# A gather-bound decoder layer: u rows lead by eight, a selection spread over the gathers, half of the last sums on VectorE

## The chip, the cores and the metric

The kernel runs on one core of one Trainium2 chip. The metric is the device time of one execution in microseconds; three runs of the kernel before gave 2003.03 us as the median (2002.46 to 2005.53). Engines are named as in the profile: PE (TensorE), PEld (its weight loads), DVE (VectorE), ACT (ScalarE), POOL (GpSimd), SP (SyncE, which only issues transfers here).

## The reference

One decoder layer over 256 tokens of width 2048: a mixing part (short convolution and mLSTM), a retrieval part (PEER), a gated input embedding, a last RMSNorm. The change touches the retrieval part:

```
q      = (xn @ wq) -> 8 heads x 2 halves x 128
scores = q . sub_keys                     (128 keys a half)
s_top, i_top = top 16 of each half;  cand = all 256 sums;  best 16 of them
idx    = i_top[0]*128 + i_top[1];    gate = softmax(best)
a[k]   = u_tab[idx[k]] . xn;         w = gelu(a) * gate
out    = sum over heads and k of w[k] * v_tab[idx[k]]
```

Each token so picks 8 x 16 = 128 rows of u_tab and as many of v_tab. A row is 2048 numbers, 8 KB. Everything is float32.

## The kernel before, in words

Tokens stand on the 128 partitions, so there are two token tiles. A **slot** is one choice of one tile: 2 tiles x 128 slots = 256 slots (SLOTS_ALL). For a slot, GpSimd gathers one row of u per partition (1 MB, `gather_u`, line 390), VectorE takes the dot product of the gathered rows with xn (`dot_product`, line 1300), ScalarE applies GELU to four slots at once (`group`, line 899), VectorE writes a diagonal matrix of the weights (`diagonal`, line 1311), GpSimd gathers the slot's row of v (`gather_v`, line 399), and TensorE multiplies the diagonal with it, four banks of 512 columns that gather the sum in PSUM (`add_rows`, line 678). There are G = 4 buffers of u rows, 4 of v rows and 4 diagonals. `gather_u(k)` waits for dot product k - 4, `gather_v(k)` and `diagonal(k)` wait for TensorE's slot k - 4.

The order on each engine is written out by hand. GpSimd first runs the subtractions `make_lo` that split the weights of the dense blocks in a high and a low part (line 381); after the last but one quarter's it issues u gathers 0 to 3, then quarters 0 to 2 of the last wq block, u 4 and 5, the last quarter, u 6 to 11, and then for each slot k `gather_v(k)` and `gather_u(k + 12)`. VectorE chooses the experts of heads in **pairs** (`choose`, 20 parts; pair 0 and pair 1 in front, the six others one part a slot, 21 slots apart), takes dot products 0 to 7, scales the exponentials of the first two pairs (`over_sum`), and then for each slot k takes dot product k + 8, diagonal k and the part of `choose` that falls to k. ScalarE converts the high parts (line 768), drains the last wq block (lines 866, 872), takes exponentials (`exp_gates`, line 882) and then the groups' GELU.

Tile 0's sum is normalised and transposed while tile 1 is gathered (slots 132 to 152), and the first four half blocks of the gate weights are multiplied ahead of time for tile 0: ScalarE converts them at slots 139 and 147, GpSimd subtracts at 150 and 158 (`PLE_EARLY`), and TensorE does all four in one go after slot 159 (lines 482 to 486). After slot 255, VectorE copies tile 1's four banks (line 1346), and normalisation, transposes and the gate blocks follow.

The lines that set this order before the change:

```python
            for k in range(SLOTS_ALL):
                gather_v(k)
                if k + U_AHEAD < SLOTS_ALL:
                    gather_u(k + U_AHEAD)
```

Of the kernel before, what the change touches and what calls it, by code (L numbers as in the profile page):

```python
# [59 lines left out]
U_AHEAD = 12  # L60
PLE_EARLY = (150, 158)
DOTS_AHEAD = 8
# [4 lines left out]
def choosing(k):  # L67

    pair, part = 2 + k // (PARTS + 1), k % (PARTS + 1)
    return (pair, part) if pair < PAIRS and part < PARTS else (None, None)  # L70
# [23 lines left out]
def build(nc, x, p, g_mix, w_in, conv_w, gate_b, g_mlstm, w_out, g_ffn, wq, keys, u_tab, v_tab,  # L94
          g_ple, w_gate, w_proj, g_final, out):
    ctx = ExitStack()
    with ctx:
# [66 lines left out]
        v_diag = [tri, last_row, mask[:, :], ones[:, :]]  # L164
        dots = sb("dots", [P, SLOTS_ALL])
# [48 lines left out]
        gate_inv = sb("gate_inv", [P, TT * PH])  # L214
        act_out = scores0[:, 0, 0:2, :].rearrange("p a n -> p (a n)")
# [64 lines left out]
        diag_ready = sem("diag_ready")  # L280
        peer_out = sem("peer_out")
# [26 lines left out]
        def _(sp):  # L308
# [33 lines left out]
            sp.wait_ge(v_used, G + TT * SLOTS)  # L342
            sp.dma_start(wp, w_proj.rearrange("(k p) n -> p k n", p=P)).then_inc(wp_in, 16)
# [13 lines left out]
        def _(pool):  # L357
# [18 lines left out]
            def make_lo(n, slot):  # L376

                for part in range(HALVES):
                    buffer = (HALVES * slot + part) % SPLIT
                    pool.wait_ge(hi_ready, n * HALVES + (part + 1))  # L380
                    pool.tensor_tensor(w_lo[buffer][:, :, :], raw[slot][:, part * KH:(part + 1) * KH, :],  # L381
                                       w_hi[buffer][:, :, :].bitcast(F32), ALU.subtract).then_inc(lo_ready, 1)
# [12 lines left out]
            def gather_v(k):  # L395

                pool.wait_ge(v_used, k + 1)
                pool.sem_inc(passed_p, 1)
                pool.indirect_dma_start(  # L399
                    out=v_rows[k % G], out_offset=None, in_=v_tab[:, :],  # L400
                    in_offset=bass.IndirectOffsetOnAxis(ap=expert[:, k:k + 1], axis=0),
                ).then_inc(v_in[k % G], 16)
# [6 lines left out]
            for k in range(0, 4):  # L409
                gather_u(k)  # L410
            for j in range(RING - 1):
                make_lo((PLE0 - 1) * RING + j, j)
            for k in range(4, 6):
                gather_u(k)
            make_lo((PLE0 - 1) * RING + 3, 3)
            for k in range(6, U_AHEAD):
                gather_u(k)
            pool.wait_ge(lo_ready, HALVES * RING * (PLE0 + 1))
            for k in range(SLOTS_ALL):
                gather_v(k)  # L420
                if k + U_AHEAD < SLOTS_ALL:
                    gather_u(k + U_AHEAD)
                if k in PLE_EARLY:
                    make_lo(PLE0 * RING + PLE_EARLY.index(k), PLE_EARLY.index(k))

# [8 lines left out]
        def _(pe):  # L434
# [234 lines left out]
            def add_rows(t, first, last):  # L669

                with pe.Fori(first, last) as i:
                    for par in range(2):
                        g = i * 2 + par
                        for s in range(G):
                            pe.wait_ge(v_in[s], g * 16 + 16)
                            pe.wait_ge(diag_ready, g * G + (s + 1))
                            for n in range(4):
                                last_mm = nc.tensor.matmul(ps[4 * t + n][:, :], v_diag[s],  # L678
                                                           v_rows[s][:, n * NB:(n + 1) * NB],
                                                           start=False, stop=True, skip_group_check=True)  # L680
                            last_mm.then_inc(v_used, 1)

            pe.wait_ge(scores_out, 6)
            for t in range(TT):
# [3 lines left out]
                if t == 0:  # L688
                    add_rows(0, 0, GROUPS // 2)
                else:  # L690
                    add_rows(1, GROUPS // 2, GROUPS // 2 + 2)
                    transpose_norm(2, (0,))
                    add_rows(1, GROUPS // 2 + 2, GROUPS // 2 + 4)
                    pe.wait_ge(xT_v, 2 * 8 + 4)
                    for j in range(SPLIT):
                        wait_half(0, PLE0, j)
                        token_half(0, 0, j, j // HALVES)
                    add_rows(1, GROUPS // 2 + 4, GROUPS)
# [25 lines left out]
        def _(act):  # L724
# [183 lines left out]
            exp_gates(1)  # L908
            group(0)
            group(1)  # L910
            for k in range(SLOTS_ALL):
# [7 lines left out]
                if k == SLOTS + 11:  # L919
                    hi_quarters(PLE0 * RING, PLE0 * RING + 1)  # L920
                if k == SLOTS + 15:
                    transposes_hi(2, range(4))
                if k == SLOTS + 19:
                    hi_quarters(PLE0 * RING + 1, PLE0 * RING + 2)
# [31 lines left out]
        def _(dve):  # L956
# [356 lines left out]

            dve.wait_ge(consts, 5)
            dve.wait_ge(pool_c, 5)
            for pair in range(2):
                dve.wait_ge(scores_out, 2 + (pair + 1))
                dve.sem_inc(passed_v, 1)
                for part in range(PARTS):
                    choose(pair, part)  # L1320
            for k in range(DOTS_AHEAD):
                dot_product(k)
            over_sum(0, 2)
            dve.wait_ge(scores_out, 2 + BLOCKS_WQ)
            for k in range(SLOTS_ALL):
                if k + DOTS_AHEAD < SLOTS_ALL:
                    dot_product(k + DOTS_AHEAD)
                diagonal(k)
                pair, part = choosing(k)
# [12 lines left out]
                if SLOTS + 20 <= k < SLOTS + 24:  # L1342
                    transposes_lo(2, (k - SLOTS - 20,))
            dve.wait_ge(v_used, G + SLOTS_ALL)
            for n in range(4):
                v.tensor_copy(h[:, 1, n * NB:(n + 1) * NB], ps[4 + n][:, :]).then_inc(peer_out, 1)
            dve.wait_ge(peer_out, 8)
# [48 lines left out]
```

## Time and profile before

| what | before |
|---|---|
| median of three runs | 2003.03 us |
| profiled execution | 2001.32 us |
| its span, first to last instruction | 1999.6 us |
| granted TensorE clock, mean | 0.984 |
| busy: PE, DVE, ACT, POOL | 1617.8, 960.3, 338.9, 1039.0 us |
| DMA queue of the gathers | 536.90 MB, 65.0% of 16 engines |

The page's picture in 40 slices (50 us each) reads from left to right: the mixing part and the dense blocks fill slices 1 to 12, the gathers slices 12 to 37, the gate blocks the rest. The DMA digit is the mean busy share of the 16 DMA engines, in tenths.

```profile
DMA  7545454454559999999999999999999999999752
GB/s 273 187 162 185 135 190 169 153 206 138 172 210 403 421 421 422 421 422 422 422 421 422 418 422 422 422 422 406 400 423 422 421 422 422 422 422 380 275 204 84
```

A busy share is an average; what a change is worth is read from the stage it lies in and from the wait that ends last there.

### The profile page before, as it was taken

How to read it: one execution, taken by the hardware profiler on the slowest of the kernel's cores; microseconds unless marked ns; L12 is line 12 of the kernel's file. 1: busy time of each engine (PE TensorE's matmuls, PEld its weight loads, DVE VectorE, ACT ScalarE, POOL GpSimd, SP SyncE). 2: the span in 40 equal slices, each digit the busy share in tenths (PEclk: the TensorE clock that was granted, in tenths of full speed). 3: DMA queues.
4: the chain of work that ended last, by engine and by line, in shares of the span. 5: the costliest groups of instructions: out<-in, count | busy, mean ns of one | idle time of the engine just before them, and what ended most of it. 6: DMA issues, size and time to landing. Idle time of an engine off the chain costs nothing.

```text
span 1999.6 us, 17549 instructions
## 1 busy us (share of the span) xinstructions
PE 1617.8 (81%) x6271; PEld 974.8 (49%) x6271; DVE 960.3 (48%) x1503; ACT 338.9 (17%) x493; POOL 1039.0 (52%) x734
## 2 busy tenths in 40 slices
PE   7999999898976777777777777877877777777898
PEld 7988899787962222222222222332322222223476
DVE  3021511702687666666666565556555555554212
ACT  5334533344420000000000000010000000000144
POOL 5878688685766333343333343446633334333185
PEclk9999999898988999999999899999999999999999
DMA  7545454454559999999999999999999999999752
GB/s 273 187 162 185 135 190 169 153 206 138 172 210 403 421 421 422 421 422 422 422 421 422 418 422 422 422 422 406 400 423 422 421 422 422 422 422 380 275 204 84
DMA packets 133595, 659.05 MB, mean 330 GB/s; under 512 B 12300, under 2 KB 12580, under 8 KB 66980
## 3 DMA queue, kind: packets, MB, share of 16 engines
q0 software_dynamic: 73728, 536.90, 65.0%
q1 hardware_dynamic: 59668, 120.94, 17.5%
q8 instruction: 28, 0.46, 0.1%
q10 hardware_dynamic: 144, 0.52, 0.1%
q14 instruction: 27, 0.22, 0.0%
HBM read 656.23 MB, written 2.10 MB: 329 GB/s over the span
## 4 chain that ended last, share of the span: by engine, by line
DMA 41%; PE 38%; DVE 10%; issue 7%; POOL 2%; ACT 1%; DVEq 0%; POOLq 0%
DMA big<-in_peer_u,expert 39%; PE ps L678 11%; DVE big L1300 5%; PE ps L469 4%; PE ps L473 4%; PE ps L471 4%; PE ps L482 4%; PE ps L486 4%; PE ps L484 4%; DMA big<-in_peer_v,expert 3%; POOL big L399 1%; DVE pos_a L1260 1%; PE ps L708 1%; POOL big L390 1%; DVE big L1155 0%
## 5 line engine op out<-in xcount | busy, mean ns | idle before, releaser
L1300 DVE CUSTOM_DVE_ANT_0 big<-big,xn 128x2048 f32<-128x2048 f32 x256 | 597.2, 2334 | 510.1 <-DMA big<-in_peer_u,expert 510.1
L678 PE MATMUL ps<-big,mix_consts 128*128 128x512 f32 x1024 | 476.8, 610 | 166.9 <-DVE mix_consts L1311 65.1
L399 POOL DMA_INDIRECT big<-in_peer_v,expert x256 | 268.5, 1049 | 659.9 <-PE ps L678 638.1
L678 PEld LDWEIGHTS ps<-big,mix_consts 128*128 128x128 f32 x1024 | 187.2, 192 | 454.8 <-issue 223.0
L390 POOL DMA_INDIRECT big<-in_peer_u,expert x256 | 266.0, 1039 | 100.3 <-issue 85.1
L381 POOL TENSOR_TENSOR w_lo<-big,w_hi 128x1024 fp32r<-128x1024 f32 x104 | 253.8, 2447 | 119.1 <-ACT w_hi L768 119.0
L678 PE MATMUL ps<-big,mask 128*128 128x512 f32 x512 | 237.8, 608 | 80.9 <-DVE mix_consts L1311 67.0
L678 PE MATMUL ps<-big,ones 128*128 128x512 f32 x512 | 237.8, 607 | 77.8 <-DVE mask L1311 73.2
L381 POOL TENSOR_TENSOR w_lo<-raw,w_hi 128x1024 fp32r<-128x1024 f32 x104 | 249.1, 2404 | 63.9 <-ACT w_hi L768 63.8
L469 PE MATMUL ps<-xT_hi,w_lo 128*128 128x256 f32 x896 | 256.0, 286 | 11.8 <-POOL w_lo L381 8.8
L473 PE MATMUL ps<-xT_hi,w_hi 128*128 128x256 f32 x896 | 255.0, 285 | 0.0
L471 PE MATMUL ps<-xT_lo,w_hi 128*128 128x256 f32 x896 | 255.0, 285 | 0.0
L899 ACT ACTIVATE scores<-dots 128x4 f32<-128x4 f32 x64 | 13.2, 206 | 1165.5 <-DVE dots L1300 1165.5
L678 PEld LDWEIGHTS ps<-big,mask 128*128 128x128 f32 x512 | 92.9, 191 | 225.2 <-DVE mix_consts L1311 130.3
L678 PEld LDWEIGHTS ps<-big,ones 128*128 128x128 f32 x512 | 92.9, 191 | 222.0 <-DVE mask L1311 126.0
L469 PEld LDWEIGHTS ps<-xT_hi,w_lo 128*128 128x128 f32 x896 | 173.6, 194 | 12.9 <-POOL w_lo L381 9.1
L471 PEld LDWEIGHTS ps<-xT_lo,w_hi 128*128 128x128 f32 x896 | 173.6, 194 | 0.0
L473 PEld LDWEIGHTS ps<-xT_hi,w_hi 128*128 128x128 f32 x896 | 173.5, 194 | 0.0
L482 PE MATMUL ps<-w_hi,xT_lo 128*128 128x512 f32 x384 | 153.9, 401 | 6.1 <-DVE xT_lo L1166 4.0
L484 PE MATMUL ps<-w_lo,xT_hi 128*128 128x512 f32 x384 | 150.9, 393 | 0.0
L486 PE MATMUL ps<-w_hi,xT_hi 128*128 128x512 f32 x384 | 150.8, 393 | 0.0
L768 ACT ACTIVATE w_hi<-big 128x1024 fp32r<-128x1024 f32 x104 | 109.9, 1059 | 179.6 <-PE ps L473 97.9
(186 smaller groups left out, 1013.6 us busy)
## 6 DMA issues: line engine op xcount, KB each, us to landing
raw<-in_w_in SPq DMA_DIRECT2D x28, 1024.0 KB, 4.9
big<-in_w_in SPq DMA_DIRECT2D x28, 1024.0 KB, 5.0
raw<-in_w_out SPq DMA_DIRECT2D x8, 1024.0 KB, 5.0
big<-in_w_out SPq DMA_DIRECT2D x8, 1024.0 KB, 5.0
raw<-in_peer_wq SPq DMA_DIRECT2D x8, 1024.0 KB, 5.0
big<-in_peer_wq SPq DMA_DIRECT2D x8, 1024.0 KB, 5.1
raw<-in_ple_w_gate SPq DMA_DIRECT2D x8, 1024.0 KB, 9.1
big<-in_ple_w_gate SPq DMA_DIRECT2D x8, 1024.0 KB, 5.0
```

Source lines behind the costliest of these rows:

```text
L381: pool.tensor_tensor(w_lo[buffer][:, :, :], raw[slot][:, part * KH:(part + 1) * KH, :], w_hi[buffer][:, :, :].bitcast(F32), ALU.subtract). ...
L390: pool.indirect_dma_start(out=u_rows[k % G], out_offset=None, in_=u_tab[:, :], in_offset=bass.IndirectOffsetOnAxis(ap=expert[:, k:k + 1], ...
L399: pool.indirect_dma_start(out=v_rows[k % G], out_offset=None, in_=v_tab[:, :], in_offset=bass.IndirectOffsetOnAxis(ap=expert[:, k:k + 1], ...
L469: nc.tensor.matmul(out_c, lo[:, k, c * P:(c + 1) * P], xT_hi[:, kk, :], start=(kk == 0 and c % 2 == 0), stop=False)
L471: nc.tensor.matmul(out_c, hi[:, k, c * P:(c + 1) * P], xT_lo[:, kk, :], start=False, stop=False)
L473: last = nc.tensor.matmul(out_c, hi[:, k, c * P:(c + 1) * P], xT_hi[:, kk, :], start=False, stop=(kk == KT - 1 and c % 2 == 1))
L482: nc.tensor.matmul(ps[2 * b + t][:, :], xT_lo[:, kk, t * P:(t + 1) * P], hi[:, k, :], start=(j == 0 and k == 0), stop=False)
L484: nc.tensor.matmul(ps[2 * b + t][:, :], xT_hi[:, kk, t * P:(t + 1) * P], lo[:, k, :], start=False, stop=False)
L486: last = nc.tensor.matmul(ps[2 * b + t][:, :], xT_hi[:, kk, t * P:(t + 1) * P], hi[:, k, :], start=False, stop=(j == HALVES * RING - 1 and ...
L678: last_mm = nc.tensor.matmul(ps[4 * t + n][:, :], v_diag[s], v_rows[s][:, n * NB:(n + 1) * NB], start=False, stop=True, skip_group_check=True)
L768: nc.scalar.activation(w_hi[(HALVES * slot + part) % SPLIT][:, :, :], raw[slot][:, part * KH:(part + 1) * KH, :], ACT.Copy).then_inc(hi_re ...
L1300: v.tensor_tensor_reduce(out=u_rows[k % G], in0=u_rows[k % G], in1=xn[:, k // SLOTS, :], scale=1.0, scalar=0.0, op0=ALU.mult, op1=ALU.add, ...
```

## The change

u leads v by 8 slots instead of 12 and the dot products lead by 4 instead of 8. VectorE chooses pair 0 and five parts of pair 1 in front; part 5 of pair 1 comes at slot 0, and from there one part a slot without a free slot between pairs. GpSimd's order at the start is two u gathers, quarter 0 of the last wq block, two u gathers, quarters 1 to 3, u 4 to 7. The early gate halves are subtracted one at a time at slots 148, 152, 158 and 164, and TensorE multiplies them one at a time, ahead of slots 160, 164, 168 and 172. TensorE's loops take four slots a turn instead of eight. In the last twelve slots TensorE sums two banks, and VectorE sums the other 1024 columns in SBUF (`add_row`, three slots behind its diagonal); GpSimd's v gathers and SyncE's last loads wait for these sums too (`v_added`), and VectorE adds them to the banks when it empties them.

```diff
-U_AHEAD = 12
-PLE_EARLY = (150, 158)
-DOTS_AHEAD = 8
+U_AHEAD = 8
+DOTS_AHEAD = 4
+FIRST_PARTS = 5
+PLE_EARLY = {148: 0, 152: 1, 158: 2, 164: 3}
+BY_VECTOR = SLOTS_ALL - 12
...
-    pair, part = 2 + k // (PARTS + 1), k % (PARTS + 1)
-    return (pair, part) if pair < PAIRS and part < PARTS else (None, None)
+    at = k + FIRST_PARTS
+    pair, part = 1 + at // PARTS, at % PARTS
+    return (pair, part) if pair < PAIRS else (None, None)
...
             sp.wait_ge(v_used, G + TT * SLOTS)
+            sp.wait_ge(v_added, SLOTS_ALL - BY_VECTOR)
...
                 pool.wait_ge(v_used, k + 1)
+                if k - G >= BY_VECTOR:
+                    pool.wait_ge(v_added, k - G - BY_VECTOR + 1)
...
-            for k in range(0, 4):
+            for k in range(0, 2):
                 gather_u(k)
-            for j in range(RING - 1):
+            make_lo((PLE0 - 1) * RING, 0)
+            for k in range(2, 4):
+                gather_u(k)
+            for j in range(1, RING):
                 make_lo((PLE0 - 1) * RING + j, j)
-            for k in range(4, 6):
-                gather_u(k)
-            make_lo((PLE0 - 1) * RING + 3, 3)
-            for k in range(6, U_AHEAD):
+            for k in range(4, U_AHEAD):
                 gather_u(k)
...
                 if k in PLE_EARLY:
-                    make_lo(PLE0 * RING + PLE_EARLY.index(k), PLE_EARLY.index(k))
+                    half = PLE_EARLY[k]
+                    make_lo(PLE0 * RING + half // HALVES, half // HALVES, (half % HALVES,))
...
-                    for par in range(2):
-                        g = i * 2 + par
+                    for par in range(1):
+                        g = i + par
...
-                            for n in range(4):
+                            for n in range(banks):
...
                     for j in range(SPLIT):
                         wait_half(0, PLE0, j)
                         token_half(0, 0, j, j // HALVES)
-                    add_rows(1, GROUPS // 2 + 4, GROUPS)
+                        add_rows(1, GROUPS + 8 + j, GROUPS + 9 + j)
+                    add_rows(1, GROUPS + 8 + SPLIT, BY_VECTOR // G)
+                    add_rows(1, BY_VECTOR // G, TT * GROUPS, 2)
...
             exp_gates(0)
-            exp_gates(1)
             group(0)
-            group(1)
...
-                    hi_quarters(PLE0 * RING, PLE0 * RING + 1)
+                    hi_quarters(PLE0 * RING, PLE0 * RING + 2)
...
-                if k == SLOTS + 19:
-                    hi_quarters(PLE0 * RING + 1, PLE0 * RING + 2)
...
+            def add_row(k):
+
+                row = v_rows[k % G][:, 2 * NB:4 * NB]
+                if k % G == 0 or k == BY_VECTOR:
+                    if k > BY_VECTOR:
+                        dve.wait_ge(v_added, k - BY_VECTOR)
+                    step.done(v.tensor_tensor(w_now[:, :], act_out[:, k:k + G], gate[:, k:k + G], ALU.mult))
+                    step.wait()
+                dve.wait_ge(v_in[k % G], k // G * 16 + 16)
+                if k == BY_VECTOR:
+                    v.tensor_scalar(v_sum, row, w_now[:, k % G:k % G + 1], None, ALU.mult).then_inc(v_added, 1)
+                else:
+                    dve.wait_ge(v_added, k - BY_VECTOR)
+                    v.scalar_tensor_tensor(out=v_sum, in0=row, scalar=w_now[:, k % G:k % G + 1], in1=v_sum,
+                                           op0=ALU.mult, op1=ALU.add).then_inc(v_added, 1)
...
-                for part in range(PARTS):
+                for part in range(FIRST_PARTS if pair else PARTS):
                     choose(pair, part)
...
-            over_sum(0, 2)
+            over_sum(0, 1)
...
                 diagonal(k)
+                if k >= BY_VECTOR + 3:
+                    add_row(k - 3)
...
+            for k in range(SLOTS_ALL - 3, SLOTS_ALL):
+                add_row(k)
             dve.wait_ge(v_used, G + SLOTS_ALL)
-            for n in range(4):
+            for n in range(2):
                 v.tensor_copy(h[:, 1, n * NB:(n + 1) * NB], ps[4 + n][:, :]).then_inc(peer_out, 1)
+            dve.wait_ge(v_added, SLOTS_ALL - BY_VECTOR)
+            for n in range(2, 4):
+                v.tensor_tensor(h[:, 1, n * NB:(n + 1) * NB], ps[4 + n][:, :], v_sum[:, (n - 2) * NB:(n - 1) * NB],
+                                ALU.add).then_inc(peer_out, 1)
```

## Rows read from the trace of the kernel before

**Rows 1.** Windows of the gathers: window, length, busy (instructions) by engine, PEclk, DMA, GB/s

```profile
544.00:632.00 88.00, 60.09 (x348) 46.73 (x347) 72.88 (x121) 17.38 (x30) 62.58 (x36) 0.86 0.69 271
1350.00:1450.00 100.00, 77.48 (x183) 33.11 (x182) 59.88 (x63) 1.02 (x5) 64.32 (x44) 1.00 0.99 403
1450.00:1750.00 300.00, 222.40 (x483) 86.53 (x482) 154.03 (x181) 3.08 (x15) 117.01 (x120) 1.00 1.01 422
1842.70:1884.00 41.30, 41.30 (x96) 18.12 (x96) 2.77 (x8) 1.53 (x2) 8.01 (x9) 1.00 0.65 231
```

**Rows 2.** Chain of waits, end of the gathers: start us, us, what

```profile
1823.65 16.41 DMA big<-in_peer_u,expert
...
1842.67 41.48 PE ps L678 x96
```

**Rows 3.** Windows of the start of the gathers

```profile
564.00:568.00 4.00, 4.00 (x36) 4.00 (x35) 3.90 (x9) 1.71 (x2) 1.45 (x1) 1.00 0.00 0
...
572.00:576.00 4.00, 1.07 (x9) 0.86 (x8) 4.00 (x5) 0.00 (x0) 2.22 (x1) 0.93 0.00 0
```

**Rows 4.** Timeline of GpSimd, start: start, us, what [idle before, releaser]

```profile
546.07 1.45 POOL L390 DMA_INDIRECT big<-in_peer_u,expert  x1 [0.17 <-issue]
...
551.28 9.47 POOL L381 TENSOR_TENSOR w_lo<-raw,w_hi 128x1024 fp32r<-128x1024 f32 x4
560.72 4.73 POOL L381 TENSOR_TENSOR w_lo<-big,w_hi 128x1024 fp32r<-128x1024 f32 x2
573.55 2.22 POOL L390 DMA_INDIRECT big<-in_peer_u,expert  x1 [8.10 <-DVE dots L1300]
...
578.00 7.97 POOL L381 TENSOR_TENSOR w_lo<-big,w_hi 128x1024 fp32r<-128x1024 f32 x2
```

**Rows 5.** Timeline of VectorE, start of the gathers

```profile
551.60 13.89 DVE L1260 TENSOR_SCALAR pos_a<-pos 128x32 uint32<-128x32 uint32 x1
...
583.65 4.46 DVE L1300 CUSTOM_DVE_ANT_0 big<-big,xn 128x2048 f32<-128x2048 f32 x1
```

**Rows 6.** Timeline of ScalarE, start of the gathers

```profile
564.53 1.06 ACT L768 ACTIVATE w_hi<-big 128x1024 fp32r<-128x1024 f32 x1 [1.85 <-PE ps L473]
567.35 1.06 ACT L768 ACTIVATE w_hi<-big 128x1024 fp32r<-128x1024 f32 x1 [1.76 <-PE ps L473]
589.49 1.09 ACT L866 ACTIVATE big<-ps 128x512 f32<-128x512 f32 x2 [21.08 <-PE ps L473]
...
595.42 0.29 ACT L882 ACTIVATE gate<-gate,neg_top 128x16 f32<-128x16 f32 x1
```

**Rows 7.** Timeline of TensorE, start of the gathers

```profile
581.63 0.58 PE L469 MATMUL ps<-xT_hi,w_lo 128*128 128x256 f32 x1 [8.56 <-POOL w_lo L381]
```

**Rows 8.** Timeline of GpSimd round slot 150

```profile
1358.49 4.64 POOL L381 TENSOR_TENSOR w_lo<-raw,w_hi 128x1024 fp32r<-128x1024 f32 x2
1363.30 2.83 POOL L399 DMA_INDIRECT big<-in_peer_v,expert  x1 [0.16 <-issue]
```

**Rows 9.** Timeline of TensorE, the early half blocks and the last slots

```profile
1420.71 0.79 PE L482 MATMUL ps<-w_hi,xT_lo 128*128 128x512 f32 x1
...
1426.60 7.03 PE L678 MATMUL ps<-big,mix_consts 128*128 128x512 f32 x16
...
1870.23 7.03 PE L678 MATMUL ps<-big,mix_consts 128*128 128x512 f32 x16
```

**Rows 10.** Timeline of GpSimd, the last v gather

```profile
1871.21 0.94 POOL L399 DMA_INDIRECT big<-in_peer_v,expert  x1 [2.49 <-PE ps L678]
```

**Rows 11.** The gathered rows from 1840 us on, by their index tile

```profile
DMA to landing us min/median/max: 5.3/5.5/8.0
```

**Rows 12.** Line 978: times, duration ns min/median/max, first and last start, forms

```profile
L978 DVE SCALAR_TENSOR_TENSOR xn<-h,rstd,scores x4: 1277/1282/1285, 1302.6 to 1889.5; 128x1024 f32<-128x1024 f32 x4
```

**Rows 13.** Timeline of VectorE, a dot product's end

```profile
1781.69 0.08 DVE L1300 DVE_READ_ACCUMULATOR2_ANT dots<- 128x1 f32 x1
```

**Rows 14.** Timeline of ScalarE, a group's GELU

```profile
1781.81 0.20 ACT L899 ACTIVATE scores<-dots 128x4 f32<-128x4 f32 x1 [19.71 <-DVE dots L1300]
```

More of the change, by code:

```diff
@@ L164, in build @@
         v_diag = [tri, last_row, mask[:, :], ones[:, :]]
+        v_sum = tmp[:, 0:2 * NB]
         dots = sb("dots", [P, SLOTS_ALL])
@@ L214, in build @@
         gate_inv = sb("gate_inv", [P, TT * PH])
+        w_now = sb("w_now", [P, G])
         act_out = scores0[:, 0, 0:2, :].rearrange("p a n -> p (a n)")
@@ L280, in build @@
         diag_ready = sem("diag_ready")
+        v_added = sem("v_added")
         peer_out = sem("peer_out")
@@ L374, in _, with make_lo @@
                       allow_small_or_imprecise_dtypes=True).then_inc(consts, 1)
-            def make_lo(n, slot):
-                for part in range(HALVES):
+            def make_lo(n, slot, parts=range(HALVES)):
+                for part in parts:
                     buffer = (HALVES * slot + part) % SPLIT
@@ L666, in _, with add_rows @@
             pe.sem_inc(v_used, G)
-            def add_rows(t, first, last):
+            def add_rows(t, first, last, banks=4):
                 with pe.Fori(first, last) as i:
-                    for par in range(2):
-                        g = i * 2 + par
+                    for par in range(1):
+                        g = i + par
                         for s in range(G):
@@ L688, in _ @@
                 if t == 0:
-                    add_rows(0, 0, GROUPS // 2)
+                    add_rows(0, 0, GROUPS)
                 else:
-                    add_rows(1, GROUPS // 2, GROUPS // 2 + 2)
+                    add_rows(1, GROUPS, GROUPS + 4)
                     transpose_norm(2, (0,))
-                    add_rows(1, GROUPS // 2 + 2, GROUPS // 2 + 4)
+                    add_rows(1, GROUPS + 4, GROUPS + 8)
                     pe.wait_ge(xT_v, 2 * 8 + 4)
```

## The prediction

> **What bounds the kernel now.** I read the page's slices first. For some 1200 us the transfers run near 422 GB/s with the 16 DMA engines full, while no compute engine is, so in the gathers a row is priced by its bytes: 1,048,576 B / 422 GB/s = 2.485 us, a u and v pair 4.97 us [rows 1]. TensorE needs less than that for a pair, so nothing inside the stretch shortens it; what can be won lies where the DMA engines aren't full. The windows show three such places. Ahead of the steady stretch, 544 to 632 us, the rate is 271 GB/s; round 1350 to 1450 us it is 403; and in the last 41 us it is 231 [rows 1]. The chain of waits names who holds the last one: 96 matmul records of the weighted sum in 41.48 us, back to back [rows 2]. Twelve v rows are left when the last u row has landed, and TensorE takes 41.48 / 12 = 3.46 us a row, over the 2.485 us of a transfer.
>
> **The head.** Before, VectorE chooses all of pairs 0 and 1 ahead of the first dot product. GpSimd has issued four u gathers from 546.07 us and can issue no fifth until a dot product frees a buffer, at 573.55 [rows 4]; at 564 to 568 the DMA engines move nothing [rows 3]. Of this wait 13.89 us is one small VectorE instruction [rows 5] that stands behind six subtractions of GpSimd [rows 4]. The blocked gather also stands ahead of the last weight quarter's subtractions (578.00) on GpSimd [rows 4]; TensorE, which had run out at 573.07 [rows 3], waits 8.56 us for them [rows 7]. ScalarE then drains the last block at 589.49 and has done the exponentials of pair 0 at 595.7 [rows 6].
>
> The change does five parts of pair 1 and moves the other fifteen into slots 0 to 14. They are late only from gather u 32, which GpSimd reaches at slot 24: ten slots, 50 us, of room; pair p is done at slot 20p - 6 and wanted at 32p - 8, so the room grows. All subtractions now precede the fifth gather, and none waits for a dot product. From 573.07 TensorE has two halves left; a half lasts 2.82 us (ScalarE's conversions at 564.53 and 567.35, each released by one [rows 6]), so the block ends at 578.7 and ScalarE starts 10.5 us sooner, at 579. What is late next is the exponentials: dot product 4 now stands behind them (the sum over pair 0 precedes the slot loop). They end 6.2 us after ScalarE's start, at 585.2; 0.4 for the sum and 2.3 for dot product 4, and u 8 is issued at 588 and moves from 590, allowing some 2 us for issue and descriptors. Nine rows (u 0 to 7, v 0) are through by then, if their own issues keep up. Measured as a start at full rate this is 590 - 9 x 2.485 = 567.6. Before, 88 us at 271 GB/s are 22.7 rows, a start of 632 - 22.7 x 2.485 = 575.6 [rows 1]. That is 8 us.
>
> It is the upper side. Dot products 0 to 3 now fall among the subtractions, and the rows show the two engines in each other's way: a dot product beside a subtraction lasted 4.46 instead of 2.29 [rows 5]. But GpSimd also kept VectorE out through six subtractions on end, 13.89 us [rows 4, 5], so it need not give a turn to each dot product. One turn of 2.2 us lost ahead of the last subtraction, and a ramp of issues at some 3.5 us a slot, cost about 3 us together. I take **5 us**; bounds 0 (all four dot products get in between, 4 x 2.2 = 9 us, and the 10.5 is nearly gone) and 9.
>
> The Trainium skill, SBUF — State Buffer, section "SBUF: two separate sides", speaks against the change here: VectorE and GpSimd take one shared port pair by turns, a VectorE instruction with two SBUF inputs too, and whichever starts first holds it for its whole instruction. By that rule each dot product that finds GpSimd between two instructions goes first, the head gives about 0, and that is rival 1 below; the 13.89 us show the lock, but held by GpSimd from one instruction to the next.
>
> **The middle.** A pair of subtractions at slot 150 (and one at 158) took GpSimd 4.64 us, and the gather issue behind it 2.83 instead of about 0.95 [rows 8]; four early half blocks in a row held TensorE for 1426.60 - 1420.71 = 5.9 us [rows 9]. Loss: (1 - 403/422) x 100 = 4.5 us [rows 1]. The same work in four pieces of 2.3 us on GpSimd and 1.5 us on TensorE fits mostly into the idle 1.3 us of TensorE's slots and the queue of rows under way. I take **3 us** back; bounds 4.5 and, if four pieces lose 1.9 each, -3.
>
> **The tail.** u ahead by eight leaves eight v rows, not twelve, behind the last u. With the same start at full rate the last u lands four rows later, 4 x 2.485 = 9.9 us, since four more v rows went ahead of it. TensorE takes two banks of the last twelve rows, 1.73 us; VectorE takes 1024 columns in one instruction, whose form is in the trace at 1282 ns [rows 12], beside a diagonal of 0.35: 1.63 us. Both are under 2.485. A buffer goes round in 1.73 us of TensorE, 1.0 to the next issue (1870.23 to 1871.21 [rows 9, 10]) and 5.3 from issue to landing when little is queued [rows 11]: 8.0 us for four rows, 2.0 each. So the transfers bind, 2.485 a row.
>
> VectorE's sum can stand in the way of a gather's issue, as dot products do: one lasted 2.83 instead of about 0.95 [rows 8], 1.9 more. That makes a round of 9.9 us, 2.5 a row, just at the limit.
>
> I take 2.6 a row. The old tail is 1884.15 - 1840.06 = 44.1 us from the last u's landing [rows 2]. The new one is 8 x 2.6 + 1.9 (last two banks or last sum) = 22.7, later by 9.9: **11.4 us** won. Bounds: issues held twice over make a round of 8.0 + 2 x 1.9 = 11.8 us, 2.95 a row, 44.1 - 9.9 - 8 x 2.95 - 3 = 7 us won (3 for the end). On the other side 16, if the last rows profit from bytes moved early (1842.7 to 1884 moved 41.3 us x 231 GB/s, 9.1 rows, though twelve were summed: 12.4 us at 2.485 a row, and half of the three rows' 7.5).
>
> **Edits at nothing.** Two more weight conversions at slot 139 (some 2 us) lie in ScalarE's idle of over 15 us between groups (one lasts 1.06 [rows 6]). The two closing copies become additions of the same width. TensorE's loop of four slots instead of eight has twice the turns; the old tail crosses such a turn without idle time [rows 1, 2], and a slot has 1.3 us to hide it. New waits on GpSimd are for sums that end before TensorE's half does. If that cover goes, the tail's upper bound is the price. After the last v nothing is different.
>
> **Sum.** 5 + 3 + 11.4 = 19.4 us. The profiled execution lasted 2001.32 (span 1999.6 and 1.7 around it): 1981.9. The runs' median is 2003.03, 1.7 above the profiled one: **1983.6 us**.
>
> **Rivals.**
> 1. *The head and the middle give nothing* (17%). VectorE and GpSimd hold each other up so that the last subtraction comes as late as before, and the four pieces cost what the two did. For it: 4.46 for 2.29 [rows 5]. Against it: the subtractions no longer wait for 573.55. Only the tail pays: 2003.0 - 11.4 = 1991.6.
> 2. *All gaps close* (11%). Head 8, middle 4.5, tail 16: 1974.5. For it: the low rates of those windows [rows 1]. Against it: the head's wait partly changes hands, to the exponentials, and a late last piece of a row can't be hidden.
> 3. *Slower: the GELU stands on the path* (5%). Dot products lead by four, so a group's GELU is asked for in the slot just before its first diagonal, not five slots ahead. ScalarE ends it some 0.3 us after the fourth dot product (from 1781.69, where VectorE reads the sum out, to 1782.01 [rows 13, 14]), and the next dot product, one slot of 4.97 us on, covers it; diagonals also lead TensorE by three slots, 15 us. It decides if this cover is not there: 63 groups that each wait 0.6 us (0.3 for the GELU, as much again until VectorE goes on) cost 38 us, 1983.6 + 38 = 2022. Against it: TensorE's slots start on landings, and ScalarE's other work near a group is under 5 us.
> 4. *No change* (4%). All three places give their lower bounds, 0 - 3 + 7 = 4 us: 1999. For it: each bound has its row. Against it: they have nothing in common but the shared turns of VectorE and GpSimd.
>
> **How the numbers follow.** The forecast has 63%, its own range 1977 to 1991. The 8-in-10 range takes in rival 1 and most of rival 2: 1975 to 1994. A measurement of this kernel can't tell less than 0.2% (4 us) from no change. Forecast and rivals 1 and 2 are faster: 0.91; rival 4: 0.04; rival 3: 0.05.
>
> **What would show it.** Right: the last weight subtraction ends near 572 to 576 and ScalarE drains the last block near 579 to 582, not 589.5; the windows at 1350 to 1450 stand near 415; after the last u landing there are eight v rows at about 2.6 us, the matmuls of the last rows separated by idle time that a v landing ends. Wrong: TensorE or VectorE back to back there; GpSimd issues of over 2 us in most of the last rows; diagonals that wait for GELU; a head that still ends at 603 with its first v gather.

## The result and the profile after

The changed kernel took 1984.26 us (median of four runs, 1984.09 to 1984.83) against 2004.28 for the kernel before on the same occasion: a ratio of 0.99, 95% interval 0.9887 to 0.9912. The forecast was 1983.6. The profiled execution lasted 1984.83 us, span 1983.1, against 2001.32 and 1999.6. Two later measurements of the same kernel gave 1987.13 and 1988.14 (ratios 0.9914 and 0.992), so one or two microseconds between kernels can't be read from medians. They are read below from the traces, from the first u gather to the first closing instruction on tile 1's sums.

The page's slices of the changed kernel (40 of 50 us each):

```profile
GB/s 272 185 155 191 128 191 172 168 193 140 177 236 392 421 422 421 422 421 422 421 422 420 419 422 422 422 421 422 399 422 422 421 422 422 422 422 421 318 199 85
```

Windows of the changed kernel (window, length, busy and instructions of PE, PEld, DVE, ACT, POOL, PEclk, DMA, GB/s); the first three answer to [rows 1]:

```profile
544.00:632.00 88.00, 71.87 (x383) 50.77 (x382) 60.65 (x87) 20.67 (x32) 68.14 (x39) 0.94 0.77 296
1350.00:1450.00 100.00, 77.28 (x178) 32.14 (x178) 54.35 (x61) 1.03 (x5) 58.78 (x43) 1.00 1.00 410
1450.00:1750.00 300.00, 225.22 (x488) 88.04 (x486) 154.51 (x181) 3.08 (x15) 119.12 (x120) 0.99 1.01 422
...
547.48:637.48 90.00, 72.60 (x362) 49.02 (x362) 61.65 (x74) 19.27 (x32) 67.65 (x39) 0.94 0.81 313
1327.48:1467.48 140.00, 108.61 (x249) 44.77 (x248) 79.53 (x88) 2.15 (x10) 80.34 (x60) 1.00 1.00 413
1844.08:1867.60 23.52, 16.94 (x32) 6.21 (x32) 14.08 (x17) 1.78 (x3) 7.95 (x5) 0.93 0.70 264
```

The same stretches of the kernel before, counted from its own first u gather (546.07):

```profile
546.07:636.07 90.00, 61.51 (x337) 45.89 (x336) 73.57 (x113) 16.61 (x30) 61.94 (x36) 0.87 0.72 284
1326.07:1466.07 140.00, 109.21 (x264) 46.77 (x264) 80.96 (x89) 5.27 (x13) 79.69 (x60) 1.00 1.00 409
1840.09:1884.17 44.08, 42.80 (x100) 18.42 (x98) 5.33 (x12) 1.78 (x3) 8.47 (x9) 1.00 0.65 235
```

Read them as an account. The steady rate is 422 in both. The head moves 313 instead of 284 GB/s in its 90 us: 90 x 29 / 422 = 6.2 us won. The middle moves 413 instead of 409: 140 x 4 / 422 = 1.3. The tail lasts 23.52 instead of 44.08 us but begins four rows later (9.9): 10.6 won. The sum is 18.1; from the first u gather to the close the traces give 1338.10 - 1320.12 = 17.98. What follows the close lasts 115.4 to 115.5 us in both, and the first u gather came 1.4 us later (547.48), so 16.5 us remain in the spans.

The chain of waits at the end (start us, us, what) has changed hands: where 41.48 us of TensorE stood [rows 2], it now runs through transfers of v, one slot of TensorE and GpSimd's issues.

```profile
1829.63 16.75 DMA big<-in_peer_v,expert
1846.38 0.27 DVE ones L1319
...
1846.66 3.62 PE ps L688 x4
...
1851.11 0.96 POOL big L408
...
1856.86 8.61 DMA big<-in_peer_v,expert
...
1865.59 1.99 PE ps L688 x4
```

### The profile page after: what moved, and what is told of

Its sections match the earlier page's. It is cut to its first block, busy times and chain, and to the rows that moved or that the text cites. A ratio compares the mean times of both kernels' runs of the same rounds, so it can differ in the third digit from the quotient of the medians.

```text
span 1983.1 us, 17550 instructions
## 1 busy us (share of the span) xinstructions
PE 1607.1 (81%) x6223; PEld 965.6 (49%) x6223; DVE 968.5 (49%) x1520; ACT 341.2 (17%) x495; POOL 1054.3 (53%) x734
## 3 DMA queue, kind: packets, MB, share of 16 engines
q1 hardware_dynamic: 59668, 120.94, 18.1%
## 4 chain that ended last, share of the span: by engine, by line
DMA 43%; PE 40%; DVE 7%; issue 6%; POOL 2%; ACT 1%; SPq 1%; DVEq 0%; POOLq 0%; ACTq 0%
DMA big<-in_peer_u,expert 37%; PE ps L688 9%; DMA big<-in_peer_v,expert 6%; PE ps L479 5%; PE ps L483 5%; PE ps L481 5%; DVE big L1308 4%; PE ps L492 4%; PE ps L494 4%; PE ps L496 4%; POOL big L408 1%; PE ps L720 1%; DVE big L1163 0%; DMA big<-in_peer_keys 0%; DVE xn L986 0%
## 5 line engine op out<-in xcount | busy, mean ns | idle before, releaser
L1308 DVE CUSTOM_DVE_ANT_0 big<-big,xn 128x2048 f32<-128x2048 f32 x256 | 606.6, 2370 | 508.1 <-DMA big<-in_peer_u,expert 508.0
L408 POOL DMA_INDIRECT big<-in_peer_v,expert x256 | 277.7, 1085 | 637.7 <-PE ps L688 610.8
L688 PE MATMUL ps<-big,mix_consts 128*128 128x512 f32 x1000 | 469.8, 613 | 159.1 <-DVE ones L1319 67.9
L688 PEld LDWEIGHTS ps<-big,mix_consts 128*128 128x128 f32 x1000 | 182.6, 192 | 442.4 <-issue 203.2
L397 POOL DMA_INDIRECT big<-in_peer_u,expert x256 | 275.4, 1076 | 91.2 <-issue 86.4
```

Of the source, the lines that this page charges most:

```text
L397: pool.indirect_dma_start(out=u_rows[k % G], out_offset=None, in_=u_tab[:, :], in_offset=bass.IndirectOffsetOnAxis(ap=expert[:, k:k + 1], ...
L408: pool.indirect_dma_start(out=v_rows[k % G], out_offset=None, in_=v_tab[:, :], in_offset=bass.IndirectOffsetOnAxis(ap=expert[:, k:k + 1], ...
L688: last_mm = nc.tensor.matmul(ps[4 * t + n][:, :], v_diag[s], v_rows[s][:, n * NB:(n + 1) * NB], start=False, stop=True, skip_group_check=True)
L1308: v.tensor_tensor_reduce(out=u_rows[k % G], in0=u_rows[k % G], in1=xn[:, k // SLOTS, :], scale=1.0, scalar=0.0, op0=ALU.mult, op1=ALU.add, ...
```

## The experiments

The main theory: the head is won by GpSimd's order alone, the middle by the four pieces, the tail by VectorE's half sums, and they add. Rivals: the spread selection gives the head; the lead by eight gives the tail.

**Pair 1 in one go (whole_pair1).** All of pair 1 is chosen ahead of the dot products, as before; GpSimd's new order stays.

```
-FIRST_PARTS = 5
+FIRST_PARTS = 20
...
+            exp_gates(1)
             group(0)
...
-            over_sum(0, 1)
+            over_sum(0, 2)
```

> The changed kernel with pair 1 chosen whole ahead of the first dot product again (all else of the change kept, GpSimd's new order too). Theory A, that three places pay separately and the head pays 5 us because both the reordered subtractions and the early dot products feed it: the fifth u gather, at 572.6 in the changed kernel, has to wait for dot product 0 behind all of pair 1, to about 580, and u 8 moves from 590 to about 593: +3 to +5 us, 1987 to 1989. Rival B, that only GpSimd's order pays, since u 8 waits for the exponentials of pair 0 (586.5) anyway: 1984 to 1985.

Measured: 1985.0 us (1984.17 to 1986.28), ratio 0.9907 (0.9892 to 0.9922); 1317.41 us from the first u gather to the close, 2.7 less than the changed kernel (1.5 of it in the tail, for the reason given there). GpSimd's timeline (start, us, what, idle before and its releaser) and the first 90 us:

```profile
565.17 9.93 POOL L388 TENSOR_TENSOR w_lo<-big,w_hi 128x1024 fp32r<-128x1024 f32 x4
579.61 2.22 POOL L397 DMA_INDIRECT big<-in_peer_u,expert  x1 [4.52 <-DVE dots L1309]
...
593.24 0.93 POOL L397 DMA_INDIRECT big<-in_peer_u,expert  x1 [4.51 <-DVE dots L1309]
```

```profile
550.17:640.17 90.00, 71.10 (x364) 48.63 (x364) 74.35 (x130) 17.95 (x32) 61.14 (x40) 0.96 0.80 321
```

The fifth gather waits 4.52 us for a dot product, yet the head moves 321 GB/s, no less than the 313 of the changed kernel. Spreading pair 1 wins nothing here; by these rates it costs 90 x 8 / 422 = 1.7 us. What goes with it is the place of the gathers' issues, shown with the head below.

**GpSimd's old order (old_order).** The selection stays spread; the gathers and the subtractions stand as before.

```
-            for k in range(0, 2):
-                gather_u(k)
-            make_lo((PLE0 - 1) * RING, 0)
-            for k in range(2, 4):
-                gather_u(k)
-            for j in range(1, RING):
+            for k in range(0, 4):
+                gather_u(k)
+            for j in range(RING - 1):
                 make_lo((PLE0 - 1) * RING + j, j)
-            for k in range(4, U_AHEAD):
+            for k in range(4, 6):
+                gather_u(k)
+            make_lo((PLE0 - 1) * RING + 3, 3)
+            for k in range(6, U_AHEAD):
                 gather_u(k)
```

> The spread selection kept, GpSimd's order of gathers and subtractions ahead of the slots as before (four u gathers, six subtractions, two gathers, the last two subtractions, two gathers). If only GpSimd's order gives the head its gain, the blocked fifth gather still holds the last two subtractions: they end near 586, 40 us after the first u gather, and the first 90 us stay near 284 GB/s, 6 us later than the changed kernel (near 1991). If the spread alone would also do, because dot product 0 now waits for the six subtractions alone and no more for pair 1: dot product 0 ends near 568, 21 us after the first u gather, the last two subtractions near 577 (31 us after), ScalarE drains the last block some 35 to 37 us after, not 43, and the first 90 us move some 300 to 310 GB/s, 1 to 3 us behind the changed kernel. Then the two edits stand in for each other, and each alone wins most of the head.

Measured: 1992.4 us (1989.0 to 1994.03), ratio 0.9941 (0.9927 to 0.9954), against 1988.14 (1986.71 to 1988.75) for the changed kernel beside it; 1326.38 us to the close, 6.2 more. Its first 90 us, then VectorE and GpSimd:

```profile
546.27:636.27 90.00, 71.03 (x353) 50.17 (x352) 53.98 (x67) 19.07 (x31) 65.30 (x36) 0.91 0.74 284
```

```profile
572.70 5.91 POOL L388 TENSOR_TENSOR w_lo<-big,w_hi 128x1024 fp32r<-128x1024 f32 x2
...
594.75 0.97 POOL L397 DMA_INDIRECT big<-in_peer_u,expert  x1 [4.77 <-DVE dots L1308]
```

```profile
591.31 0.17 DVE L1300 RECIPROCAL gate_inv<-gate_sum 128x2 f32<-128x2 f32 x1 [17.23 <-ACT gate L894]
```

Neither branch of the expectation held whole. As the second said, the subtractions end at 578.6 (32.3 us after the first gather) and ScalarE drains the last block at 584.96 (38.7 after), 4.7 us sooner than before on the same count. But none of it reaches the transfers: 284 GB/s, as before. The last row names the wait: VectorE idles 17.23 us until the exponentials let it go on to dot product 4, which frees a buffer for u 8. Before, dot products 4 to 7 stood ahead of that wait (u 8 went out 44.4 us after the first gather, here 48.5), so the shorter lead spends what the earlier drain wins. The old order was not run with the spread and the old leads together, which would show that by itself. In this kernel u 8 is issued 9.79 us after the drain (594.75 - 584.96), in the changed kernel 9.78 (589.95 - 580.17). So with the new leads GpSimd's order alone gives the head, by an earlier drain, and the spread alone gives none of it.

**Dot product 4 ahead of the exponentials (dot4_first).** This takes that wait out of the way.

```
-            over_sum(0, 1)
-            dve.wait_ge(scores_out, 2 + BLOCKS_WQ)
             for k in range(SLOTS_ALL):
                 if k + DOTS_AHEAD < SLOTS_ALL:
                     dot_product(k + DOTS_AHEAD)
+                if k == 0:
+                    over_sum(0, 1)
+                    dve.wait_ge(scores_out, 2 + BLOCKS_WQ)
```

> The changed kernel with dot product 4 ahead of the wait for the exponentials of pair 0 (the scaling of pair 0 and the wait for the scores stand behind it). Theory A, that u 8 is late because dot product 4 stands behind the exponentials: u 8 is issued at about 585 instead of 590 and the DMA engines' gap at 588 to 592 closes, -2 to -4 us. Rival B, that the start is bound by GpSimd's issues, 2.8 to 3.0 us each while VectorE works without a gap (590 to 610 us at 315 to 355 GB/s): within 1 us of the changed kernel.

Measured: 1983.4 us (1983.05 to 1985.68), ratio 0.9902 (0.9886 to 0.9917), beside 1987.13 (1985.37 to 1988.99) for the changed kernel; 1317.23 us to the close, 3.1 less than the 1320.34 of that run. GpSimd, then the first 90 us:

```profile
586.79 0.93 POOL L397 DMA_INDIRECT big<-in_peer_u,expert  x1 [0.30 <-issue]
...
593.47 0.94 POOL L397 DMA_INDIRECT big<-in_peer_u,expert  x1 [4.50 <-DVE dots L1308]
```

```profile
548.78:638.78 90.00, 74.41 (x368) 50.34 (x368) 62.53 (x75) 19.28 (x32) 67.95 (x40) 0.94 0.83 328
```

u 8 goes out 38.0 us after the first gather instead of 42.5, and the head moves 328 GB/s instead of 313 (90 x 15 / 422 = 3.2 us). So in the changed kernel the exponentials are the wait that took the place of the one removed; here u 9 waits for them (4.50 us).

**Early half blocks in pairs (mid_pairs) and at other slots (mid_shift).** The first puts them back at slots 150 and 158, TensorE doing all four in one go (its lines are left out below). The second only moves the pieces.

```
-PLE_EARLY = {148: 0, 152: 1, 158: 2, 164: 3}
+PLE_EARLY = {150: (0, 1), 158: (2, 3)}
...
-PLE_EARLY = {148: 0, 152: 1, 158: 2, 164: 3}
+PLE_EARLY = {146: 0, 150: 1, 162: 2, 166: 3}
```

> The changed kernel with the early gate halves as before: two subtractions together at slots 150 and 158, and TensorE's four half blocks in one go. Theory A, by the windows from 1350 to 1450 us (4.5 us lost before, 2.8 after): +1.7, 1986. Rival B, that the loss hangs on one stall of GpSimd near slot 157 (an issue 2.6 us late for nothing the profile shows, in both kernels) and on nothing that the change moved: 1984.3 within 0.6.

> The changed kernel with the four early subtractions at slots 146, 150, 162 and 166 instead of 148, 152, 158 and 164. Theory A, that the 2.7 us still lost in the middle are one collision, the subtraction at slot 158 right behind a stall of GpSimd of 2.59 us that recurs every 53 slots whatever the kernel: the window of 140 us from 780 us after the first u gather moves 419 GB/s instead of 413, -1.5 to -2 us. Rival B, that each subtraction costs its part wherever it stands: 413 again, no difference.

Measured: mid_pairs 1987.09 us (1984.49 to 1988.77), ratio 0.9917 (0.9903 to 0.993); 409 GB/s in the 140 us of the middle, as before, but 1319.53 us to the close, no more than the changed kernel: its tail is 1.7 us shorter, for the reason given there. mid_shift 1987.07 (1982.78 to 1988.24), ratio 0.9914 (0.9899 to 0.9928), with the second of these windows, behind that of mid_pairs:

```profile
1328.79:1468.79 140.00, 108.14 (x251) 44.97 (x249) 80.28 (x86) 2.35 (x10) 77.26 (x61) 1.00 1.00 409
1328.99:1468.99 140.00, 108.61 (x250) 44.85 (x249) 79.28 (x91) 1.64 (x8) 77.27 (x61) 1.00 1.01 421
```

So a piece by itself costs next to nothing, and the 413 of the changed kernel has one cause, which its GpSimd timeline shows:

```profile
1384.59 2.37 POOL L397 DMA_INDIRECT big<-in_peer_u,expert  x1 [2.59 <-issue]
1386.98 2.36 POOL L388 TENSOR_TENSOR w_lo<-raw,w_hi 128x1024 fp32r<-128x1024 f32 x1
1389.50 2.83 POOL L408 DMA_INDIRECT big<-in_peer_v,expert  x1 [0.16 <-issue]
```

GpSimd stalls 2.59 us ahead of one gather with nothing that the trace names, and the third of the four pieces (slot 158), with its slow gather behind, falls on the same slot; the rate at 1390 to 1400 is 312 GB/s. mid_shift puts the same stall (1385.54) between pieces. Its middle wins 140 x 8 / 422 = 2.7 us, but the close came after 1320.22 us, no sooner: at 1580 to 1620 its rate was 414 instead of 422, and its tail was 0.6 us longer. Whether such small losses elsewhere are chance stays open.

**The tail: no sum on VectorE (no_vsum), a lead of twelve (lead12), eight rows instead of twelve (vsum8).**

```
-BY_VECTOR = SLOTS_ALL - 12
+BY_VECTOR = SLOTS_ALL            # no_vsum: four banks on TensorE for every row
...
-U_AHEAD = 8
-DOTS_AHEAD = 4
+U_AHEAD = 12                     # lead12
+DOTS_AHEAD = 8
...
-BY_VECTOR = SLOTS_ALL - 12
+BY_VECTOR = SLOTS_ALL - 8        # vsum8
```

What follows from these lines is left out: no_vsum also has no sums, additions and waits for VectorE, and lead12 gives ScalarE the second group's GELU ahead of the slots, as before.

> The changed kernel with TensorE summing all four banks of the last twelve rows and VectorE none. Theory A, that VectorE's sum lifts TensorE's bound of 3.43 us a row: 8 rows x 3.43 + 3.5 = 30.9 us after the last u landing instead of 23.5, +7.4: 1991.7. Rival B, that the shorter lead of u (eight rows left instead of twelve) is what pays and the sum only moves work: 1984 to 1986.

> The changed kernel with the old leads, u twelve slots and dot products eight ahead, all else of the change kept. Theory A: the tail has twelve rows at 2.69 us, 34 us instead of 23.5 + 9.9 (the last u lands four rows earlier): +1; the head gains, since dot products 4 to 7 and with them u 8 to 11 no longer stand behind the exponentials of pair 0: -2 to -4. Sum 1981 to 1984. Rival B, that the shorter lead is itself what pays in the tail: +4 or more, 1988 and above.

> The changed kernel with VectorE summing in the last eight rows, not twelve. Theory A, that in slots 244 to 247 the half work of TensorE saves nothing and its idle of 2.3 to 3.0 us there lets the granted clock fall (0.93 in the tail, two slots at half rate): the clock stays at 1.00 and the tail from the last u landing to the first closing copy is 22.0 instead of 23.5 us, -1.5. Rival B, that the tail's length is set by the transfers and by held issues alone: the same tail within 0.5 us.

Measured: no_vsum 1993.46 us (1989.38 to 1995.63), ratio 0.9953 (0.994 to 0.9967), 1326.53 to the close. lead12 1987.94 (1982.39 to 1989.48), ratio 0.9916 (0.9901 to 0.993), 1319.60 to the close. vsum8 1987.06 (1984.96 to 1988.75), ratio 0.9915 (0.9901 to 0.9929), 1319.62. Their tails, from the last u landing, in that order:

```profile
1841.83:1872.17 30.34, 29.06 (x68) 12.34 (x66) 3.94 (x7) 1.78 (x3) 4.71 (x5) 1.00 0.56 202
```

```profile
1834.95:1868.89 33.94, 26.07 (x52) 9.15 (x50) 20.49 (x26) 1.78 (x3) 13.63 (x9) 0.95 0.79 305
```

```profile
1847.58:1869.63 22.05, 17.16 (x36) 5.68 (x34) 13.95 (x17) 1.78 (x3) 7.87 (x5) 1.00 0.72 279
```

With the kernel before and the changed one, no_vsum and lead12 make a square. Put on one footing (the eight-row tails begin 9.9 us later), the tails are 44.1 before, 40.3 with the lead alone, 33.9 with VectorE's sums alone and 33.5 with both. The sums win 10.2 us by themselves; the lead adds half a microsecond to them, and wins 3.8 without them. In the head, where lead12 was expected to win 2 to 4 us, it moves 319 GB/s instead of 313 (1.3 us). Over the whole stretch the shorter lead wins nothing: 1319.60 us to the close with the old leads, 1320.12 to 1320.34 with the new.

vsum8 shows what holds the rest. TensorE in the changed kernel, then in vsum8:

```profile
1836.75 3.45 PE L688 MATMUL ps<-big,mask 128*128 128x512 f32 x4 [2.26 <-DVE mix_consts L1319]
1841.73 1.98 PE L688 MATMUL ps<-big,ones 128*128 128x512 f32 x4 [1.53 <-DVE mask L1319]
1846.66 5.33 PE L688 MATMUL ps<-big,mix_consts 128*128 128x512 f32 x8 [2.95 <-DVE ones L1319]
...
1857.24 1.98 PE L688 MATMUL ps<-big,mix_consts 128*128 128x512 f32 x4 [1.22 <-DMA big<-in_peer_v,expert]
1860.67 1.98 PE L688 MATMUL ps<-big,mix_consts 128*128 128x512 f32 x4 [1.45 <-DMA big<-in_peer_v,expert]
```

```profile
1850.13 1.98 PE L688 MATMUL ps<-big,mix_consts 128*128 128x512 f32 x4 [1.23 <-DVE ones L1319]
1852.60 1.98 PE L688 MATMUL ps<-big,mix_consts 128*128 128x512 f32 x4 [0.49 <-DVE mix_consts L1319]
...
1867.62 1.98 PE L688 MATMUL ps<-big,ones 128*128 128x512 f32 x4 [0.46 <-DMA big<-in_peer_v,expert]
```

While u rows still land, a half slot of TensorE leaves up to 3 us idle in 4.97. The granted clock is then 0.66 at 1830 to 1840, and four matmuls take 3.45 us, mostly at the lower level (1.2 GHz; mean 0.57), instead of 1.98 at 2.4 GHz. The slot at 1846.66 falls into it and gives its buffers back late: the v gather behind it is issued at 1851.11 after [3.93 <-PE], and 1857.24 and 1860.67 wait for landings. In vsum8 the last rows with u beside them are whole slots (1.3 us idle), the clock stays at 1.00 and the last eight rows start 2.44 to 2.66 us apart. The slow slot is a matter of place: in whole_pair1 and mid_pairs it fell one slot earlier and the tails were 22.0 and 21.9 us; in the changed kernel's three profiles they were 23.4 to 24.0.

What then sets the 2.5 us a row is the transfers. The trace has sixteen landing events for a row, and the row is there with the last of them. In vsum8 the last eight rows are there at 1850.02, 1852.48, 1854.96, 1857.63, 1860.09, 1862.57, 1865.06 and 1867.50 us: 2.50 apart, against 2.485 for a row at 422 GB/s. TensorE starts each sum 0.11 or 0.12 us later, also where the rows name VectorE. Each of the last four gathers has been issued 2.7 to 3.0 us before the row ahead of it is there, so the four buffers do not hold them up. The mean rate of the tail, 279 GB/s, hides this, as one window shows:

```profile
1850.00:1851.00 1.00, 0.86 (x2) 0.49 (x3) 0.96 (x3) 0.98 (x2) 0.68 (x1) 1.00 0.06 25
```

A share of 0.06 is one DMA engine of sixteen, with its part of the rate (422 / 16 = 26 GB/s). The others had run out of rows; this one was still at work on an older one: of the row that is there at 1852.48 the first event stands at 1845.29. In the changed kernel the landings from 1844.06 on are 2.45 to 2.48 us apart but for two, 3.20 and 3.42, behind the late gather. They cost 1.7 us, about what vsum8 wins (23.52 - 22.05 = 1.5).

**The three together (all_three), beside the changed kernel again (after_third; after_again stood beside dot4_first, vsum8 and mid_shift).** all_three has the edits of dot4_first, vsum8 and mid_shift.

> The changed kernel itself, beside the next three on the same chip. Every theory: 1984 to 1986, 1320 us from the first u gather's issue to the first closing copy.

> The changed kernel itself, beside the two others of this call. It measured 1984.3 and 1987.1 on two occasions: 1984 to 1987 here, with 1320.1 to 1320.4 us from the first u gather to the first closing addition if what varies lies ahead of the gathers.

> Dot product 4 ahead of the exponentials, VectorE's half sums over eight rows, and the early half blocks at slots 146, 150, 162 and 166, together. Times are counted from the first u gather to the first closing addition, 1320.1 us in the changed kernel. If the gains seen singly add: 2.9 (head) + 2.5 (the middle window from 413 to about 421 GB/s) + 1.5 (a tail of 22.0 instead of 23.5): 1313.2 us, and a whole time near 1979. If what a place wins is given back at the next (the middle alone gave back its 2.5 us later): about 1316 to 1317, a whole time near 1982 to 1983, with the window's rate up all the same and the loss in another window.

Measured: after_again 1987.13 us (1320.34 to the close), after_third 1988.14 (1320.23), all_three 1983.92 (1982.87 to 1984.79; 1316.84), ratios to the kernel before 0.992 (0.9907 to 0.9934) and 0.9899 (0.9884 to 0.9914) for the last two. Windows of all_three:

```profile
549.34:639.34 90.00, 75.33 (x369) 50.50 (x368) 62.82 (x75) 19.28 (x32) 67.59 (x40) 0.94 0.82 327
1329.34:1469.34 140.00, 109.28 (x248) 45.21 (x247) 77.95 (x88) 1.44 (x7) 79.38 (x60) 0.99 1.00 412
1844.30:1866.18 21.88, 17.17 (x36) 5.69 (x34) 13.95 (x17) 1.78 (x3) 7.65 (x5) 1.00 0.72 282
```

The head's and the tail's gains are there at once (90 x 14 / 422 = 3.0, and 1.6); the middle's is not. At 1396.88 TensorE ran a slot at the lower clock (5.39 us for eight matmuls, not 3.70), the next v gather waited 5.41 us for it, and a piece of subtraction came right behind: 354 GB/s at 1406 to 1426. The best version measured is thus 3.4 us shorter to the close than the changed kernel, 4.2 by the medians of one occasion; that is only 0.4 us below dot4_first alone (1317.23).

## Why the prediction came out

**The place and the total held.** 18.0 us came from the gathers where 19.4 were summed, all three places in the forecast order. That the median of the first occasion lies only 0.7 us from the forecast is in part luck: the three terms missed by +1.2, -1.7 and -0.8 us, and the medians of the later occasions lie 3.5 and 4.5 above it. The profiles put that difference outside the gathers. The first u gather stood at 547.48, 549.69 and 549.63 us in the changed kernel's three profiles, at 546.07 in the one of before; in the twelve profiles of kernels with the change or parts of it, whose code is the same up to there, it ranges from 545.64 to 550.17. The first 100 us had a granted clock of 0.98, 0.97 and 0.95 in the three, 1.00 before. What follows the close lasted 115.5, 117.2 and 116.9 us. What moves these stretches is open.

**The head: 5 forecast, 6.2 measured.** The chain of waits is the one forecast. The timelines of GpSimd and then of ScalarE, in the changed kernel:

```profile
562.93 9.47 POOL L388 TENSOR_TENSOR w_lo<-big,w_hi 128x1024 fp32r<-128x1024 f32 x4
572.56 2.82 POOL L397 DMA_INDIRECT big<-in_peer_u,expert  x1 [0.16 <-issue]
...
589.95 0.97 POOL L397 DMA_INDIRECT big<-in_peer_u,expert  x1 [4.76 <-DVE dots L1308]
...
596.55 2.95 POOL L408 DMA_INDIRECT big<-in_peer_v,expert  x1 [0.30 <-issue]
```

```profile
580.17 1.08 ACT L878 ACTIVATE big<-ps 128x512 f32<-128x512 f32 x2 [10.52 <-PE ps L483]
```

The last subtraction ends at 572.4 (572 to 576 forecast), the drain is at 580.17 (579), u 8 is issued at 589.95 (588). Two terms of its 3 us of deductions missed, in opposite directions. No turn was lost to dot products among the subtractions: the second one, begun at 557.61, took 16.94 us and ended behind the last subtraction.

```profile
557.61 16.94 DVE L1308 CUSTOM_DVE_ANT_0 big<-big,xn 128x2048 f32<-128x2048 f32 x1 [0.20 <-DMA big<-in_peer_u,expert]
```

That refutes rival 1. The rule of the Trainium skill (SBUF — State Buffer, "SBUF: two separate sides"), that whichever of the two starts first holds the shared ports for its whole instruction, was read in the prediction as turn by turn; here GpSimd kept VectorE out across six instructions, not one, and the measurement decides.

The ramp, put at 3.5 us a slot, was slower: while VectorE works without a gap, gather after gather takes 2.82 to 3.04 us to issue (596.55 above), one per dot product, some 6.4 us for a u and v pair; 315 GB/s at 590 to 602. The spread selection was counted at nothing, but with pair 1 in one go (whole_pair1) the ramp is faster: issues of 0.93 between those of 1.9 to 2.9, and 385 GB/s at 592 to 604. The difference is where an issue begins. First the dot product beside 596.55 in the changed kernel, then a gather of whole_pair1 with the dot product beside it:

```profile
596.41 2.27 DVE L1308 CUSTOM_DVE_ANT_0 big<-big,xn 128x2048 f32<-128x2048 f32 x1
```

```profile
596.78 0.93 POOL L397 DMA_INDIRECT big<-in_peer_u,expert  x1 [0.30 <-issue]
```

```profile
596.91 2.27 DVE L1309 CUSTOM_DVE_ANT_0 big<-big,xn 128x2048 f32<-128x2048 f32 x1
```

The issue that begins 0.14 us inside a dot product ends 0.8 us behind it (599.50, the dot product 598.68); the one that begins 0.13 us ahead of a dot product takes its 0.93. Both hold for every issue from 589 to 612 us in these two profiles: inside, it ends 0.80 to 0.82 us behind the dot product, else it takes 0.93 to 0.97. The Trainium skill, DMA: Bandwidth & Descriptors, section "SWDGE vs HWDGE vs iDMA", says that GpSimd writes the descriptor rings into SBUF and that VectorE locks it out of them during a two-port perf mode. The trace agrees that the issue waits for VectorE, 2.95 beside the usual 0.94; that the dot product runs in such a mode no run here shows. Each of these slots carries a part of a choice in both kernels, pair 1's or pair 2's, of other lengths; that they shift the issues to one side or the other is likely, but was not tried.

**The middle: 3 forecast, 1.3 measured.** The mechanism held (mid_shift moves 421 of 422). The size failed on the recurring stall and the third piece in one slot, which the prediction had not looked for. What the four pieces win over the two pairs does not show in the whole: mid_pairs closes as early.

**The tail: 11.4 forecast, 10.6 measured.** "The transfers bind, 2.485 a row" held: eight rows at 2.48 us are 19.8, the last half sum and the step to the close 2.1, and the two late rows 1.7, within 0.1 of the 23.5 measured. The mean of 264 GB/s in the tail does not speak against it, as vsum8 shows. The step that missed is the allowance: 2.6 a row was meant for held issues, but these last 1.3 to 1.85 us beside VectorE's sums, not 2.83, and delay nothing in vsum8. In its place stands the granted clock, which is not in the sum and costs 1.5. The round of a buffer, put at 8.0 us, is 10.1 in vsum8 (released at 1852.11, issued at 1852.95, its sum begun at 1860.21 and ended at 1862.19): 2.52 a row, as the rows wait for one another's transfers. The lead by eight, which the working puts first, is worth 0.5 beside the sums. The lower bound of 7 comes to 7.6 by its own terms.

**The rivals.** Rival 1 fell with the head, rival 4 with it. Rival 3 fell too: the diagonals (line 1319) waited for TensorE alone, 8.1 us in 9 waits of 256, and never for a GELU. Rival 2's head of 8 needs the exponentials out of the way: dot4_first comes to 90 x (328 - 284) / 422 = 9.4 us.

## What to carry to other kernels

Where two engines hold each other up by a queue, the order on one of them may be the whole gain, and the edit beside it may do nothing: undo each by itself before keeping both. After a wait has gone, look for the next one on the same chain (here the exponentials) and move what does not need it ahead of it. An engine that is given half of another's work can leave that one idle enough to lose its clock; hand work over only where it binds. A mean rate over sixteen DMA engines can look half empty while the engine that ends last still sets the pace: look at when rows land.

## What the runs showed of the hardware

GpSimd's gathers stall 2.59 us at the same places in the queue in all 13 profiles: gathers 113, 325 and 431 counted from 0, and in seven of them 219, so 106 apart; the trace names no releaser. In the head VectorE instructions were held 13.89 us [rows 5] and 16.94 us behind a run of GpSimd subtractions. A gather's issue that begins inside a dot product ends 0.8 us behind it; one that begins 0.13 us ahead takes 0.93. The sixteen landing events of a row lie up to 7.2 us apart in the full stretch (1840.33 to 1847.55 for the last u row of vsum8), so the last engine is nearly three rows behind the first. TensorE's granted clock fell during half slots with 2.3 to 3 us idle of 4.97. Beside whole slots it fell now and then too: between 1387 and 1402 us, behind a wait of 2.1 to 2.3 us for a late landing, the next slot took 5.39 us in three profiles (all_three, lead12, whole_pair1) and 3.70 in the nine others of kernels with the change or parts of it; what decides this was not found.
